# One 512-column multiply whose result nobody reads is taken out of a mixture-of-experts router

**Profile.** The page is one execution under the profiler, slowest core; times in us unless marked ns, Lnnn a source line. Parts: engine busy times, 40 slices in busy tenths (PEclk is TensorE's granted clock), DMA queues, the critical chain, the costliest instruction groups (busy, mean ns, idle before and its releaser), DMA issues.

```text
span 1170.0 us, 13097 instructions
## 1 busy us (share of the span) xinstructions
PE 985.1 (84%) x5388; PEld 478.9 (41%) x5388; DVE 311.7 (27%) x689; ACT 133.2 (11%) x324; POOL 65.7 (6%) x40
## 2 busy tenths in 40 slices
PE   9999999967777677987999999999767767778866
PEld 8875653323213223342488766433132132232422
DVE  2365352201101101130354763522111111112203
ACT  2124010000000000000132221000000000000002
POOL 3100000000000000000082300000000000000000
PEclk9999999989879989988999999999899898799888
DMA  9925989999999999999993547899999999999996
GB/s 371 413 85 213 416 312 421 425 427 428 427 429 429 428 429 425 429 425 423 412 391 144 216 176 327 309 422 429 427 428 427 428 429 427 429 427 426 425 422 251
DMA packets 40162, 442.44 MB, mean 378 GB/s; under 512 B 4482, under 2 KB 4866, under 8 KB 13092
## 3 DMA queue, kind: packets, MB, share of 16 engines
q1 hardware_dynamic: 39956, 441.48, 90.5%
q10 hardware_dynamic: 144, 0.12, 0.0%
HBM read 440.53 MB, written 1.05 MB: 377 GB/s over the span
## 4 chain that ended last, share of the span: by engine, by line
PE 55%; DMA 36%; DVE 3%; SPq 3%; issue 2%; ACT 1%; DVEq 0%; POOL 0%; POOLq 0%
PE psum L1956 53%; DMA sb_weights<-moe_w_down 31%; DMA sb_weights<-moe_w_gate 5%; SPq L731 2%; SPq L737 1%; PE psum L2619 1%; DVE sb_weights L1815 1%; PE psum L2199 0%; DVE sb_hT L1203 0%; PE psum L2487 0%; DVE sb_x L1835 0%; ACT sb_weights L1100 0%; PE psum L1994 0%; DVE sb_small L1168 0%; PE psum L1967 0%
## 5 line engine op out<-in xcount | busy, mean ns | idle before, releaser
L1956 PE MATMUL psum<-sb_weights,sb_hT 128*32 128x512 f32 (+3 forms) x2312 | 422.5, 612 | 102.4 <-DMA sb_weights<-moe_w_gate 59.8
L1956 PE MATMUL psum<-sb_weights 128*32 128x512 f32 (+10 forms) x1784 | 351.8, 543 | 41.4 <-DMA sb_weights<-moe_w_down 35.3
L1956 PEld LDWEIGHTS psum<-sb_weights,sb_hT 128*32 128x32 f32 (+2 forms) x2312 | 140.4, 127 | 360.8 <-issue 278.5
L1956 PEld LDWEIGHTS psum<-sb_weights 128*32 128x32 f32 (+5 forms) x1784 | 143.2, 142 | 233.3 <-issue 186.0
L1828 DVE TENSOR_TENSOR sb_hn<-sb_hn,psum 128x512 f32<-128x512 f32 x72 | 49.4, 686 | 223.7 <-PE psum L1956 223.5
L1956 PE MATMUL psum<-sb_hT,sb_weights 128*128 128x256 f32 (+1 forms) x400 | 88.8, 380 | 0.6 <-DVE sb_hT L1203 0.5
L1956 PEld LDWEIGHTS psum<-sb_hT,sb_weights 128*128 128x128 f32 (+1 forms) x400 | 74.0, 187 | 12.8 <-issue 1.1
L1956 PE MATMUL psum<-sb_weights,sb_x 128*128 128x192 f32 (+2 forms) x448 | 72.1, 320 | 6.4 <-issue 5.7
L1956 PEld LDWEIGHTS psum<-sb_weights,sb_x 128*128 128x128 f32 x448 | 69.1, 203 | 11.1 <-issue 9.9
L1820 DVE COPY sb_weights<-psum 96x512 f32<-96x512 f32 (+1 forms) x20 | 13.7, 686 | 178.5 <-PE psum L1956 178.5
L1815 DVE TENSOR_TENSOR sb_weights<-sb_weights,psum 96x512 f32<-96x512 f32 (+1 forms) x22 | 15.0, 683 | 151.6 <-PE psum L1956 151.6
(11 more groups left out here) (230 smaller groups left out, 470.2 us busy)
## 6 DMA issues: line engine op xcount, KB each, us to landing
sb_weights<-moe_w_gate SPq DMA_DIRECT2D x58, 2048.0 KB, 24.6
sb_weights<-moe_w_down SPq DMA_DIRECT2D x58, 2048.0 KB, 27.0
sb_weights<-moe_w_up SPq DMA_DIRECT2D x48, 2048.0 KB, 27.1
sb_weights<-moe_w_up SPq DMA_DIRECT2D x22, 1024.0 KB, 19.8
sb_weights<-moe_w_gate SPq DMA_DIRECT2D x24, 512.0 KB, 7.1
sb_weights<-od_w_in_units SPq DMA_DIRECT2D x6, 2048.0 KB, 27.3
sb_weights<-ev_w_in_units SPq DMA_DIRECT2D x5, 2048.0 KB, 25.1
sb_weights<-moe_w_up SPq DMA_DIRECT2D x16, 512.0 KB, 10.4
```

Of the source, the lines that this page charges most:

```text
L1956: return nc.tensor.matmul(o, l, r, start=start, stop=stop, skip_group_check=True)
```

**Timings so far.**

| what | value |
| --- | --- |
| median of 3 runs | 1170.35 us (1170.03 to 1171.16) |
| the profiled execution: own time, span | 1171.89 us, 1170.0 us |
| TensorE busy | 985.1 us, 84% of the span |
| VectorE busy | 311.7 us, 27% |
| HBM over the span | 377 GB/s |
| chain that ended last | PE 55%, DMA 36%, DVE 3% |
| gather of tile 0 (16 records of 128x96), first layer | starts at 149.20 us, takes 2.00 us |
| the same, second layer | starts at 729.90 us, takes 3.31 us |
| granted clock, 729.50 to 731.00 us and 733.00 to 734.00 us | 0.78 and 0.63 |

**Task.**

```python
for layer in range(2):
    h = rmsnorm(x, norm_mix[layer])
    x = x + mixer[layer](h)
    h = rmsnorm(x, norm_ffn[layer])
    x = x + hierarchical_moe(h, ...)          # the router is at its head
return rmsnorm(x, norm_final)

def hierarchical_moe(h, ...):
    group = top_1(softmax(h @ w_grp + b_grp))
    two experts = top_2(softmax(logits of that group))
    for e in range(32):
        y = y + gates[:, e] * ((silu(h @ w_gate[e]) * (h @ w_up[e])) @ w_down[e])
```

**Change tried.** The call `keep_warm(HALF, bank=1)` in `route` is taken out; `HALF` is 512. It was executed once in each of the two layers. The call with 192 columns, three lines below, stays.

```diff
                 for b in range(4):
                     pe.wait_ge(hT_done, stages(2 * layer + 1) + 5)
                     gather_tile(0, b)
-                keep_warm(HALF, bank=1)
 
                 pe.wait_ge(mask_done, TILES * layer + 2)
                 mm(psum[:, 0, 32:64], before, rt_M[:, 1], False, True).then_inc(rank_psum, 1)
```

**Outcome.** The edit hardly moved the run time (+0.16%).

| | before | after |
| --- | --- | --- |
| median of 20 runs each | 1170.6 us (1169.8 to 1173.1) | 1173.47 us (1170.4 to 1175.7) |
| runs under 1171.1 us | 13 of 20 | 4 of 20 |
| runs over 1173.3 us | 0 of 20 | 10 of 20 |
| profiled execution: time, span | 1171.89 us, 1170.0 us | 1172.71 us, 1170.6 us |
| ratio of times, 95% interval | | 1.0016 (1.0009 to 1.0023) |

The kernel became slower, by 0.16% (1.1 to 2.7 us by the interval). The medians lie further apart, by 2.9 us, and the means by 2.2 us: the times of one kernel spread over 3 to 5 us and partly bunch, so a median can jump from one bunch to another. The marks of 1171.1 and 1173.3 us were set after the times were seen; they count how the change moved executions from the low times to the high ones. One profile of each kernel is read for what a high time is made of, and the times for how often it occurs.

The account below looks back on a forecast made before the run. The short router path to the first quarter of expert weights was taken to bound the weight stream's restart, and so the end: 1170.35 - 0.1 - 1.1 = 1169.15 us, told as 1169.2, range 1167.8 to 1172.3 us.

Parts of the forecast that it names:

- the path through the router: Rank multiplies of tile 1, mask, gather, first quarter of expert weights: a shift moves stream restart and end by nearly as much.
- The 0.1 us of the first layer: First layer: TensorE's weight loads resume at 151.92 us, the filler ends at 152.09 us; removal gains about 0.1 us.
- the 1.1 us: Second layer, clock low: without the filler, rank multiplies start near 733.1 us instead of 734.27 us, some 1.1 us earlier.
- The way to the other side: Low clock also in first layer, lasting into second's gather and first quarter: about 1172.4 us; slower by over 0.2%: chance 0.13.
- Its price: Cost of a low stretch, from the gather of 16 records (3.31 us low, 2.00 us upper): about 1.3 to 1.7 us.

**Why the prediction was wrong.**

The forecast was 1169.2 us in a range of 1167.8 to 1172.3 us, 1.2 us of gain; measured were 1173.47 us against 1170.6 us, by the ratio 1.1 to 2.7 us of loss. The removed 512-column multiply is called the filler here; a low stretch is a stretch in which the granted clock is 0.50.

**The main cause.** The filler cost no time, so its removal gained none, and its columns helped to keep TensorE's clock up. Without them the clock falls to its lower level, 1.2 GHz, in more executions, behind the rank multiplies of tile 1 (which wait for a mask from VectorE, and behind which the filler of 192 columns stands): over the first quarter of the expert weights and at times the gather of tile 1 ahead of it. This is the path on which the weight stream waits. A low stretch there costs 1.3 to 1.6 us for each layer that it hits. The numbers: the path from the gather of tile 0 to the first new transfer took 7.18 to 7.21 us in each of the eight router passes of all profiles with the clock up and that order of work, with the filler or without. It took 8.47 to 8.77 us in each of the eight with a low stretch. With this filler and the smaller one both taken out no run of 12 was under 1171.1 us (13 of 23 of the kernel before were), 1.4 to 3.9 us of loss by the ratio. With both kept as instructions but narrowed to 8 columns again none of 12 was (4 of 17 before). So for the two fillers together it is shown that columns decide, and that missing instructions are not needed for a loss. For this filler alone it is inferred from that, from the profiles and from the mean granted clock, which was 0.936 in 75 runs of the kernel before and 0.932 in 31 of the changed one.

**Step by step.**

- That the path through the router sets the restart of the stream, and the restart the end, was right. From the second layer's first transfer to the end it took 431.3 to 432.7 us in eight of the nine profiles, wherever that transfer stood; in the ninth 433.8 us.
- The 0.1 us of the first layer was nothing: with the clock up the rank multiplies follow the gather's start after 2.73 us with the filler and 2.74 us without. VectorE's mask decides.
- The step that failed is the 1.1 us by which the rank multiplies of the second layer were to start earlier. They were read from one execution in which a low stretch lay on the gather of tile 0: it took 3.31 us in place of 2.00, and only so did the filler end behind the mask. That stretch belonged to the execution, not to the layer: in another profile with the filler it lay on the gather of the first layer. In a profile with the filler and the clock up in the second layer the gather took 2.00 us and the rank multiplies followed its start after 2.73 us, as without the filler. None of the twelve router passes profiled without the full filler had the low stretch on that gather, so the gain was never seen. It is not refuted for an execution that has it there: the clock fell 0.43 us after the start of the gather, ahead of the filler, which can therefore be neither the cause nor the cure of it.
- The way to the other side named in the prediction, a low stretch in the first layer, is what the profile after shows: 153.8 to 157.2 us, granted clock 0.50, the path 8.75 us in place of 7.18. Its price, put at 1.3 to 1.7 us, held (1.3 to 1.6 us). Its weight was too small: it was one rival beside a sum taken from a single execution, where the forecast had to be a mean over where low stretches fall. After the change 10 of 20 runs were over 1173.3 us, before none.
- Part of the warning could be read before: around the filler TensorE was busy for 1.99 of 2.30 us, and the filler was 1.05 us of it. With the filler gone it was busy for 1.45 of 2.50 us, and the clock fell right behind. This does not happen each time: in six router passes with the same multiplies and only this filler missing, the clock fell behind the rank multiplies in three and stayed up in three.

The Trainium skill, "TensorE: Matmul & The Clock Gate", Part 1, says that recent activity of the engine sets the gate, and that the monitor runs free of the kernel, so that the same kernel meets it differently from run to run. The traces agree: the changed kernel, profiled twice, had its low stretch in the first layer's router one time and in the second's the other. Of all nine profiles four had one in the first layer's and four in the second's, two of them in both.

**What stays open.** How large the effect of this filler alone is: 1.1 to 2.7 us of loss in the first comparison, -0.1 to +1.9 us on a second chip, where a filler of 8 columns in its place showed none (1170.39 us, -1.2 to +1.3 us by the ratio). Taking it from one layer alone cost nothing that could be measured (1171.0 and 1171.73 us against 1171.48). That low stretches are more frequent at this place is inferred from the times and from the mean granted clock, which does not name the place. In the profiles low stretches were as frequent with the full filler in its place (2 of 4 router passes) as without (6 of 12), and only their place differs. With the filler both lay on the gather of tile 0, ahead of the filler, so they say nothing of it; behind the rank multiplies it was none of 4 with the filler (two of these had just had theirs on the gather) and 6 of 12 without, too few to settle it. How much of the added low time lies outside the routers is open too.

**What to carry to other kernels.**

A multiply that computes nothing and ends before the wait of TensorE in which it stands does costs no time and may hold the clock, so before it is removed look at what runs behind it: if the next multiplies lie on the path that releases transfers, a low stretch of the clock there can go to the end nearly in full. Read a granted clock under 1.00 in a profile as an event of that execution, and take no duration for a sum from inside it unless the same lines of another layer or run show it too. Where the times of one kernel spread wider than the effect looked for, compare the distributions of tens of runs, and not medians of three.

**What the runs showed of the hardware.**

The clock fell though TensorE was never idle for long: the longest gap in the first layer's router after the change was 0.73 us, and the rest was multiplies of 32 to 192 columns. The same gap and the same multiplies left the clock up in other executions (0.74 us in the repeat of the changed kernel).

A further 1.6 us of spread arises in the first 14 us of the kernel: against the kernel before, the same point of the first mixer was reached 0.34 us earlier (with the filler in the first layer only, 12.14 against 12.48 us) to 1.28 us later (with the filler ahead of the gather, 13.76 us), in code that no change touched. In the late one the same multiplies ran slower: 16 records of 128x128 took 3.94 us, 2.92 in the kernel before and 2.64 in the early one. A profile's granted clock reads 1.00 for these first microseconds, but the trace has no record of the clock there: the first one, of the upper level, stands at 5.9 us in the early one, at 6.7 us in the kernel before and at 10.4 us in the late one. That the clock was low until then fits the slower multiplies and is not recorded.
